# The last rows of a decoder block: final norm by halves, two pieces through GpSimd and ScalarE, branches turned round

**Profiler page.** One profiled execution on the slowest core, in us unless ns is written; L12 is line 12 of the kernel. 1 busy time (PEld: TensorE's weight loads), 2 busy tenths in 40 slices (PEclk: granted clock), 3 DMA queues, 4 the chain that ended last, 5 costly groups with the idle time before them and its releaser, 6 DMA issues.

```text
span 1621.3 us, 22719 instructions
## 1 busy us (share of the span) xinstructions
PE 1250.8 (77%) x9409; PEld 848.7 (52%) x9409; DVE 579.2 (36%) x992; ACT 383.7 (24%) x549; POOL 15.3 (1%) x49
## 2 busy tenths in 40 slices
PE   7999999999999999875755755755755655645854
PEld 6888888888888888742422422422422422412522
DVE  6766776767767654400200200201101102002012
ACT  6444343443434335310100100100100100100101
POOL 0000000000001000000000000000000000000000
PEclk9999999999999999898977978987978888887978
DMA  7655555555555586999999999999999999999996
GB/s 260 194 172 176 156 162 176 158 179 157 158 180 184 187 307 238 362 382 423 428 426 426 427 424 427 427 424 428 426 425 427 425 428 427 424 428 427 422 427 251
DMA packets 151222, 526.31 MB, mean 325 GB/s; under 512 B 11232, under 2 KB 77056, under 8 KB 117888
## 3 DMA queue, kind: packets, MB, share of 16 engines
q1 hardware_dynamic: 146112, 523.04, 81.9%
q10 hardware_dynamic: 5056, 2.50, 0.5%
HBM read 523.42 MB, written 2.10 MB: 324 GB/s over the span
## 4 chain that ended last, share of the span: by engine, by line
PE 52%; DMA 45%; DVE 1%; issue 1%; SPq 1%; ACT 0%; DVEq 0%; ACTq 0%
DMA wslot<-in_w 44%; PE pair L1006 12%; PE pair L1008 12%; PE pair L1007 12%; PE pair L1317 7%; PE four L1261 2%; PE pair L1339 2%; PE four L1101 1%; PE four L1352 1%; DMA wslot<-in_w_in 1%; SPq L571 0%; PE four L1071 0%; PE four L1105 0%; PE four L1089 0%; DVE resid L1882 0%
## 5 line engine op out<-in xcount | busy, mean ns | idle before, releaser
L1317 PE MATMUL pair<-wslot,gates 128*32 128x256 f32 x4096 | 315.6, 476 | 244.5 <-DMA wslot<-in_w 244.5
L1317 PEld LDWEIGHTS pair<-wslot,gates 128*32 128x32 f32 x4096 | 172.3, 136 | 392.2 <-issue 350.4
L1456 DVE TENSOR_TENSOR w_lo<-wslot,w_hi 128x2048 fp32r<-128x2048 f32 x107 | 244.1, 2288 | 47.9 <-ACT w_hi L697 47.1
L697 ACT ACTIVATE w_hi<-wslot 128x2048 fp32r<-128x2048 f32 x107 | 204.8, 1914 | 146.9 <-DMA wslot<-in_w_in 60.9
L1006 PE MATMUL pair<-w_hi,act_hi 128*128 128x512 f32 x576 | 229.1, 398 | 0.0
L1799 DVE SCALAR_TENSOR_TENSOR qa<-qa,pair 128x128 f32<-128x128 f32 x32 | 9.2, 288 | 607.7 <-ACT qa L915 607.7
L1008 PE MATMUL pair<-w_hi,act_lo 128*128 128x512 f32 x576 | 224.7, 390 | 0.0
L1007 PE MATMUL pair<-w_lo,act_hi 128*128 128x512 f32 x576 | 224.1, 389 | 0.0
L1339 PE MATMUL pair<-wslot,qa 128*32 128x512 f32 x992 | 120.0, 612 | 33.7 <-ACT qa L917 18.0
L915 ACT ACTIVATE qa<-pair 128x128 f32<-128x128 f32 x32 | 8.9, 277 | 512.5 <-PE pair L1317 512.5
L1006 PEld LDWEIGHTS pair<-w_hi,act_hi 128*128 128x128 f32 x576 | 108.2, 188 | 23.4 <-issue 2.7
(11 more groups left out here) (263 smaller groups left out, 1050.3 us busy)
## 6 DMA issues: line engine op xcount, KB each, us to landing
wslot<-in_w SPq DMA_DIRECT2D x191, 2048.0 KB, 32.2
wslot<-in_w_in SPq DMA_DIRECT2D x43, 1024.0 KB, 5.1
wslot<-in_w_in SPq DMA_DIRECT2D x128, 256.0 KB, 3.6
wslot<-in_w_out SPq DMA_DIRECT2D x16, 1024.0 KB, 5.1
wslot<-in_w_br_attn SPq DMA_DIRECT2D x8, 1024.0 KB, 5.0
wslot<-in_w_br_hgrn SPq DMA_DIRECT2D x8, 1024.0 KB, 5.1
resid<-in_x SPq DMA_DIRECT2D x4, 512.0 KB, 7.7
resid<-in_x SPq DMA_DIRECT2D x2, 1024.0 KB, 8.5
```

Source lines behind the costliest of these rows:

```text
L697: nc.scalar.activation(w_hi[u % UNITS][:, :, :], w_raw[:, u % UNITS], ACT.Copy).then_inc(hi_ready, 1)
L1317: last = nc.tensor.matmul(hp[c * SL:(c + 1) * SL, 0:2 * P], xg[:, kk, q * SL:(q + 1) * SL], wslot[:, at:other + 1:other - at, k * CH + c * ...
L1456: nc.vector.tensor_tensor(w_lo[u % UNITS][:, :, :], w_raw[:, u % UNITS], w_hi[u % UNITS][:, :, :].bitcast(F32), ALU.subtract)\
```

**Old kernel.**

| what | value |
|---|---|
| time, median of 3 runs (lowest, highest) | 1622.39 us (1622.15, 1622.83) |
| the profiled execution: its time, its span | 1623.19 us, 1621.3 us |
| HBM read over the span | 523.42 MB, 324 GB/s |
| chain that ended last: TensorE, DMA | 52%, 45% |
| VectorE's root, ten small operations and the reduction ahead of them | from 1610.79 to 1612.96 us |
| VectorE's square of one 128 x 512 piece | 0.69 us |
| ScalarE's square of one piece, start to start | 0.72 us |
| one DMA issue on SyncE, median | 0.335 us |
| from a store's issue to its landing, min, median, max | 2.1, 2.7, 2.9 us |

**Reference program.**

```python
def rmsnorm(x, g):
    x32 = x.astype(jnp.float32)
    y = x32 * lax.rsqrt(jnp.mean(x32 * x32, axis=-1, keepdims=True) + EPS)
    return (y * g.astype(jnp.float32)).astype(x.dtype)
...
    h = h + hierarchical_moe(hn, w_router_group[l], b_router_group[l], w_router_expert[l],
                             b_router_expert[l], w1[l], w3[l], w2[l])
return rmsnorm(h, final_norm_g)
```

**Patch.** Of the eight pieces, (1, 2) is now summed in PSUM and (0, 3) on VectorE (before: the other way round), so the closing group makes two matmuls for (1, 2) behind the last expert's gate. The main end is now inside `If(n_over < 1)` on every engine, entered ahead of the wait for the last product, and the overflow path with its own copy of the end stands behind it under `If(n_over > 0)`; before, the overflow block lay between the squares and the root on VectorE. The root is computed for each half by itself, in nine operations instead of eleven; the second half's are set between scalings of the first. Pieces (1, 0) and (1, 1) are copied to SBUF by ScalarE, multiplied with the gain by GpSimd, and scaled with the root by ScalarE. There are eight stores of 256 KB instead of four of 256 KB and two of 512 KB.

```diff
-        in_psum = [(0, 0), (0, 1), (0, 2), (0, 3), (1, 0), (1, 1)]
-        by_sum = [(1, 2), (1, 3)]
+        in_psum = [(0, 0), (0, 1), (0, 2), (1, 0), (1, 1), (1, 2)]
+        by_sum = [(0, 3), (1, 3)]
+        act_outs = [(1, 0), (1, 1)]
...
 # SyncE
+            with sp.If(n_over < 1):
+                for c in range(NC):
+                    sp.wait_ge(o_ready, c + 1)
+                    store(0, c)
+                for n, (b, c) in enumerate(act_outs):
+                    sp.wait_ge(o_act, n + 1)
+                    store(b, c)
+                    sp.wait_ge(o_ready, NC + n + 1)
+                    store(b, c + 2)
+                sp.wait_ge(stored, 16 * TB * NC)
             with sp.If(n_over > 0):
...
 # GpSimd
+            with pool.If(n_over < 1):
+                pool.wait_ge(g3_in, 16)
+                for n, (b, c) in enumerate(act_outs):
+                    pool.wait_ge(h_saved, n + 1)
+                    nc.gpsimd.tensor_tensor(h_part(b, c), h_part(b, c), norm_g[:, c * CH:(c + 1) * CH], ALU.mult).then_inc(by_g, 1)
...
 # ScalarE, behind the six squares
+                for b, c in act_outs:
+                    nc.scalar.activation(h_part(b, c), last_part(b, c), ACT.Copy).then_inc(h_saved, 1)
+                act.wait_ge(rstd_ready, 3)
+                for n, (b, c) in enumerate(act_outs):
+                    act.wait_ge(by_g, n + 1)
+                    nc.scalar.activation(h_part(b, c), h_part(b, c), ACT.Copy, scale=stat[:, 12 + b:13 + b]).then_inc(o_act, 1)
...
 # TensorE, closing group, behind the last expert's gate
                     if closing and q == GX - 1:
+                        take_rows(1, 2)
+                        scatter_early(last_part(1, 2), 1, 2, False)
                         break
...
 # VectorE
+                for b, c in by_sum:
+                    add_square(b, c)
+                dve.wait_ge(sq_done, NC - 1)
+                root_first(0)
+                for n in range(2):
+                    root_slope(0)
+                    root_better(0)
+                root_slope(0)
+                root_last(0)
+                dve.wait_ge(rstd_ready, 2)
+                scaled_out(0, 0)
+                scaled_out(0, 1)
+                dve.wait_ge(sq_done, len(in_psum))
+                root_first(1)
+                root_slope(1)
+                scaled_out(0, 2)
+                root_better(1)
+                root_slope(1)
+                scaled_out(0, 3)
+                root_better(1)
+                root_slope(1)
+                root_last(1)
+                dve.wait_ge(rstd_ready, 3)
+                for c in (2, 3):
+                    scaled_out(1, c)
```

More of the change, by code:

```diff
@@ L208, in hybrid_block @@
         nwt = small[:, 40:40 + 2 * TB]
+        root = small[:, 58:58 + 3 * TB].rearrange("p (n b) -> p n b", n=3)
         fsq = small[:, 48:48 + TB * (NC + 1)].rearrange("p (b c) -> p b c", b=TB)
@@ L424, in hybrid_block @@
         sq_done = sem("sq_done")
-        eps_set = sem("eps_set")
+        by_g = sem("by_g")
+        h_saved = sem("h_saved")
+        o_act = sem("o_act")
         over_saved = sem("over_saved")
@@ L613, in _, with store @@
             sp.wait_ge(over_ready, 1)
-            sp.wait_ge(y_done, 1)
             n_over = sp.value_load(over_i[0:1, LIST:LIST + 1], min_val=0, max_val=LIST)
+            def store(b, c):
+                cols = slice(c * CH, (c + 1) * CH)
+                sp.dma_start(out[0, b * P:(b + 1) * P, cols], resid[:, b, cols]).then_inc(stored, 16)
+            with sp.If(n_over < 1):
[8 more added lines that the diff above has]
+                sp.wait_ge(stored, 16 * TB * NC)
             with sp.If(n_over > 0):
+                sp.wait_ge(y_done, 1)
                 with sp.Fori(0, n_over) as j:
@@ L624, in _ @@
                         load_expert(e, s, s)
[L625 to L629, removed]
+                for n, (b, c, width) in enumerate(out_parts):
+                    cols = slice(c * CH, (c + width) * CH)
+                    sp.wait_ge(o_ready, n + 1)
+                    sp.dma_start(out[0, b * P:(b + 1) * P, cols], resid[:, b, cols]).then_inc(stored, 16)
+                sp.wait_ge(stored, 16 * len(out_parts))
         @block.gpsimd
@@ L672, in _ @@
                     .then_inc(fold_ready, 1)
+            pool.wait_ge(over_ready, 1)
+            n_over = pool.value_load(over_i[0:1, LIST:LIST + 1], min_val=0, max_val=LIST)
+            with pool.If(n_over < 1):
[3 more added lines that the diff above has]
+                    nc.gpsimd.tensor_tensor(h_part(b, c), h_part(b, c), norm_g[:, c * CH:(c + 1) * CH], ALU.mult).then_inc(by_g, 1)
         @block.scalar
@@ L933, in final_square @@
                 return nc.scalar.activation(act_scratch, src, ACT.Square, scale=D ** -0.5, accum_out=fsq[:, b, c:c + 1])
[L934 to L939, removed]
-            with act.If(n_over > 0):
+            with act.If(n_over < 1):
+                act.wait_ge(y_done, 1)
+                nc.scalar.activation(yg4[0:HB, :], pair[1][0:HB, 1, :], ACT.Copy).then_inc(yg4_act, 1)
+                for n, (b, c) in enumerate(in_psum):
+                    act.wait_ge(fin_ready, b * NC + c + 1)
+                    final_square(last_part(b, c), b, c).then_inc(sq_done, 1)
+                    act.wait_ge(sq_done, n + 1)
+                for b, c in act_outs:
[4 more added lines that the diff above has]
+                    nc.scalar.activation(h_part(b, c), h_part(b, c), ACT.Copy, scale=stat[:, 12 + b:13 + b]).then_inc(o_act, 1)
+            with act.If(n_over > 0):
+                act.wait_ge(y_done, 1)
+                nc.scalar.activation(yg4[0:HB, :], pair[1][0:HB, 1, :], ACT.Copy).then_inc(yg4_act, 1)
+                for n, (b, c) in enumerate(in_psum):
+                    act.wait_ge(fin_ready, b * NC + c + 1)
+                    final_square(last_part(b, c), b, c).then_inc(sq_done, 1)
+                    act.wait_ge(sq_done, n + 1)
                 act.wait_ge(rstd_ready, 1)
@@ L1289, in before_last @@
                     for b, c in by_sum:
-                        scatter_early(last_part(b, c - 2), b, c, True).then_inc(part_ready, 1)
-                    for c in range(NC):
+                        scatter_early(last_part(b, c - 2 * b), b, c, True).then_inc(part_ready, 1)
+                    for c in range(NC - 1):
                         scatter_early(last_part(0, c), 0, c, False)
                     pe.wait_ge(part_added, len(by_sum))
-                    for b, c in in_psum[NC:]:
+                    for b, c in in_psum[NC - 1:-1]:
                         take_rows(b, c)
@@ L1369, in _, with scatter_last @@
             last.then_inc(y_done, 1)
[L1370 to L1376, removed]
-            with pe.If(n_over > 0):
+            def scatter_last(b, c, start):
+                r = slice(c * SL, (c + 1) * SL)
+                nc.tensor.matmul(last_part(b, c), swT4[r, b * P:(b + 1) * P], yg4[r, :], start=start, stop=True).then_inc(fin_ready, 1)
+            with pe.If(n_over < 1):
+                pe.wait_ge(yg4_act, 1)
+                pe.wait_ge(yg4_dve, 1)
+                for b in range(TB):
+                    for c in range(NC):
+                        scatter_last(b, c, (b, c) in by_sum)
+            with pe.If(n_over > 0):
+                pe.wait_ge(yg4_act, 1)
+                pe.wait_ge(yg4_dve, 1)
+                for b in range(TB):
+                    for c in range(NC):
+                        scatter_last(b, c, (b, c) in by_sum)
                 pe.wait_ge(over_saved, len(in_psum))
@@ L1795, in group @@
                             dve.wait_ge(part_ready, n + 1)
-                            nc.vector.tensor_tensor(h_part(b, c), h_part(b, c), last_part(b, c - 2), ALU.add).then_inc(part_added, 1)
+                            nc.vector.tensor_tensor(h_part(b, c), h_part(b, c), last_part(b, c - 2 * b), ALU.add).then_inc(part_added, 1)
                     dve.wait_ge(ge_exp, g * GX + (q + 1))
@@ L1830, in _ @@
             nc.vector.tensor_copy(over_i[0:1, :], idx).then_inc(over_ready, 1)
-            nc.vector.memset(fsq[:, :, NC:NC + 1], EPS).then_inc(eps_set, 1)
+            link(nc.vector.memset(fsq[:, :, NC:NC + 1], EPS))
             dve.wait_ge(over_ready, 1)
@@ L1834, in _ @@
             group(GROUPS - 1, True)
[L1835 to L1843, removed]
@@ L1844, in _, with add_square, root_first, root_slope @@
-            dve.wait_ge(sq_done, len(in_psum))
-            with dve.If(n_over > 0):
+            with dve.If(n_over < 1):
+                steps_before = chain.n
+                v, y, t = (root[:, n, :] for n in range(3))
+                def add_square(b, c):
+                    dve.wait_ge(fin_ready, b * NC + c + 1)
+                    nc.vector.tensor_tensor(h_part(b, c), h_part(b, c), last_part(b, c), ALU.add).then_inc(fin_added, 1)
+                    dve.wait_ge(fin_added, b + 1)
```

(45 more changed lines are left out.)

**After the run.** Change in run time: +0.13%.

The changed kernel takes 1625.16 us (median of 20 runs, 1622.77 to 1627.57) against 1622.69 us (median of 20 runs, 1622.07 to 1624.38) for the kernel before: 2.5 us more, a ratio of 1.0013 with a 95% interval of 1.0007 to 1.0019. The profiled execution took 1625.3 us and has a span of 1623.5 us (before: 1623.19 and 1621.3 us).

A forecast was written before the change was run, and what follows sets the result against it. Weights arriving bound the span to 1602.6 us, then VectorE's end and the stores; 1.2 - 0.2 - 0.2 - 0.6 was written as about 0.4 us gained, up to 1.2, 0.7 taken: 1621.7 us, range 1620.7 to 1622.8.

The forecast's parts named there:

- size class: Whole kernel: change within 0.2% given chance 0.93, faster by over 0.2% 0.03, slower 0.04.
- smallest gain: Whole kernel: sum 1.2 - 0.2 - 0.2 - 0.6, written as about 0.4 us gained at least; 0.7 taken.
- the step on the two moved matmuls: TensorE before the last product: 1.4 us of slack against some 1.8 us added, up to 0.4 lost, 0.2 taken.
- everything ahead of 1602.6 us as untouched: Span up to 1602.6 us: weights arriving, not changed by the edit.
- VectorE would finish 1.6 us earlier: VectorE's end of the kernel: finishes at about 1616.5 instead of 1618.08 us, 1.6 us earlier.
- GpSimd was given only its own time, 1610.0 to 1615.1: Kernel end: ScalarE and GpSimd have 1610.0 to 1615.1 us for two copies and two products.
- The strongest way to be slower: GpSimd products at the end: 9 us a piece if cost grows with columns, kernel ending at about 1635 us.
- Stores: earlier by 1.2 us, the wait up by at most 0.2: SyncE's last store: issued at about 1616.9, not 1618.1 us; its 2.4 us wait stays or grows by 0.2.
- The jump behind SyncE's last wait: SyncE after its last wait: jumping over the overflow block costs some 0.6 us.

**Why the prediction was wrong.**

It forecast 1621.7 us, within 1620.7 to 1622.8; the changed kernel takes 1625.16 us, 2.5 us more than the kernel before. The size class, no change of more than 0.2%, was right; the direction and the range were not. Its smallest gain was also miscounted: stores 1.2 us earlier, less 0.2 on TensorE, 0.2 on the last wait and 0.6 for a jump, leave 0.2 us, not the 0.4 that it wrote; it took 0.7.

**The main cause lies ahead of the end, in TensorE's clock, together with two matmuls that took its slack.** From the begin of the last expert's second half to its last product the changed kernel took 13.30 us against 10.86. Its 64 matmul records took 6.01 us instead of 3.66, at a granted clock of 0.58 instead of 1.00, after a wait of 4.54 us instead of 1.99. The Trainium skill, TensorE: Matmul & The Clock Gate, section "HAM oscillation — how this bites in real kernels", tells of the same thing, a wait for data after which the next matmuls start at half clock; the trace agrees with 4.54 us of wait and 0.58 of clock behind it. Behind these records the two matmuls of piece (1, 2) stood where TensorE had waited 1.38 us for the last 256 KB.

The two factors cost more together than one by one: at whole clock the two matmuls cost 0.09 us (10.95 against 10.86); half clock without them costs 1.05 us (11.91); half clock with them 2.4 to 2.9 us (13.30 to 13.75). The kernel before with a longer wait made ahead of the second half, by leaving out four early matmuls, took 1623.09 us (ratio 0.9992 to 1.0011), and the same with the two matmuls moved behind the gate 1625.20 us (1.0004 to 1.0023).

So the step that failed is the one on the two moved matmuls, "up to 0.4 us is lost; I take 0.2". At whole clock they cost less than that, 0.09 us. The step counted the slack at the clock of one profile, and treated everything ahead of 1602.6 us as untouched. With four idle matmuls in the wait the clock stayed whole, the stretch was 10.96 us and the time 0.8 us over the kernel before, but that run doesn't prove that they kept the clock: it stayed whole in two runs with nothing in the wait too.

**Why the wait was longer.** The early sums and the first half were done at 1587.65, not 1590.81. The early sums have one matmul fewer (18 records instead of 20), and the clock, which in the kernel before had fallen among these sums (0.86 there), stayed whole and fell in the wait instead. From their start to the first half went 10.45 us in the kernel before and 7.90 in the changed one; five runs with one matmul fewer and the fallen clock had 9.6. So 0.85 us come from the change and 1.70 from where the clock fell. The latter isn't set by the program: of seven profiled kernels with the changed order of early sums, two kept the clock whole there and had it at half in nearly all of the second half (6.01 and 6.24 us behind waits of 4.54 and 4.59). Of the five in which it fell among the sums, the three with nothing put into the wait had 4.91, 3.66 and 3.66 us behind waits of 2.88, 2.87 and 2.86.

**VectorE would finish 1.6 us earlier: by 0.9.** Counted from the last product, its last scaling ended after 13.53 us instead of 14.41. The root by halves and the branch out of the path did as forecast: the reduction follows the last square by 0.03 us instead of 0.79. The step that failed is that GpSimd was given only its own time, 1610.0 to 1615.1. GpSimd's product held VectorE: a root operation of 0.22 us took 0.97, up to the end of the product, and without the products the stretch from last product to end fell from 18.01 to 16.93 us. With the new end alone and the matmuls as before, VectorE's roots ran later beside GpSimd, two root operations were held, and the stretch grew to 19.79 us, the time to 1625.92 us. The Trainium skill, SBUF — State Buffer, section "Who interferes with whom", says that a VectorE instruction with two SBUF inputs contends with a GpSimd instruction that reads SBUF, and one with at most one doesn't; the trace agrees: the operations held read SBUF twice, and two scalings from PSUM beside the products took 1.41 us together, as before.

**The strongest way to be slower, GpSimd at 9 us a piece: no.** Its two products of 512 columns took 2.49 us together. The 2.3 us that it had needed for 32 columns wasn't a price by columns. (The 9 us don't follow either: sixteen times the columns, with most of the 2.3 us growing by them, would be over 18 us.)

**Stores: earlier by 1.2 us, the wait up by at most 0.2: not earlier at all.** The last issue ended 14.85 us behind the last product in both kernels, 1.32 us behind VectorE's last scaling instead of 0.44, and the wait after it was 2.6 instead of 2.4 us. Four pieces (1.05 MB) came free within 0.8 us, and their transfer took 2.75 us without a gap, at 371 GB/s. With two of them issued by ScalarE, SyncE's last issue came 1 us sooner and ScalarE's 0.3 us sooner than the last had, but the transfer took 2.75 us again and the end moved by 0.1 us. The prediction saw the four pieces come together and left out their transfer.

**The jump behind SyncE's last wait, 0.6 us: mis-sized.** From the end of that wait to the end of the span are 0.56 us in the changed kernel and 0.38 before, so about 0.2 us, from figures rounded to 0.1.

In sum, forecast +0.2 up to the last product and -0.9 behind it; measured +2.44 and +0.38 in the profiled execution, which at 1625.3 us lies near the median. With idle matmuls in the wait and no GpSimd products the kernel took 1623.48 us, 0.5 us over the kernel before with an interval that takes in no change: nothing large is left beside the two causes, but no gain is shown either. What stays open: in how many of the 20 runs the clock fell where it did in the profile, since the other runs show only their mean clock, and how far single kernels really differ where intervals of about 0.1% overlap.

**What to carry to other kernels.**

Where TensorE waits for data, slack is read at one clock and may be spent at another, here at half: before work is moved into a short wait, add the time that the matmuls ahead would take at half clock, and look at whether the work moved away makes an earlier wait longer. A helper engine isn't free because it has time: look at which operations of VectorE read SBUF twice while GpSimd works, and let the products fall on operations that read PSUM. And several output pieces that are ready at once end later than the engines' last instruction tells; count the bytes that are left at that point.

**What the runs showed of the hardware.**

A VectorE operation on 128 x 1 elements was held for 0.97 to 1.19 us, to the end of a GpSimd product over 128 x 512, while reductions and operations with one SBUF input beside the same products kept their 0.15 us. And one program of TensorE had its half-clock stretch at different places in different runs, with 4.91, 6.01 and 6.24 us for the same 64 records (3.66 at whole clock).
